# Five weight-chunk buffers in place of three, with half the scratch for GpSimd's DMA descriptors

**Profiler page.** One profiled execution on the slowest core, in us unless ns is written; L12 is line 12 of the kernel. 1 busy time (PEld: TensorE's weight loads), 2 busy tenths in 40 slices (PEclk: granted clock), 3 DMA queues, 4 the chain that ended last, 5 costly groups with the idle time before them and its releaser, 6 DMA issues.

```text
span 3064.0 us, 28135 instructions
## 1 busy us (share of the span) xinstructions
PE 2658.1 (87%) x7653; PEld 1314.3 (43%) x7653; DVE 2092.9 (68%) x5123; ACT 1290.1 (42%) x3718; POOL 1192.4 (39%) x1104
## 2 busy tenths in 40 slices
PE   7898999999998887888899878887899977777877
PEld 6665555555544442333354434332444432222222
DVE  2546666787676666777766776777666777677666
ACT  1113344656444443445443444445444444444444
POOL 2002443434443433443443344444444444444442
PEclk9999999999999999999999999999999999999999
DMA  7867999999999999999999999999999999999998
GB/s 280 314 247 276 413 409 420 413 385 388 420 402 420 420 421 389 422 420 390 421 421 420 391 394 409 421 421 388 420 419 419 416 418 417 419 406 416 413 421 341
DMA packets 183690, 1214.97 MB, mean 397 GB/s; under 512 B 20738, under 2 KB 21262, under 8 KB 50021
## 3 DMA queue, kind: packets, MB, share of 16 engines
q0 software_dynamic: 155904, 1124.11, 89.2%
q1 hardware_dynamic: 27629, 89.08, 7.8%
HBM read 1208.47 MB, written 38.37 MB: 407 GB/s over the span
## 4 chain that ended last, share of the span: by engine, by line
DMA 41%; PE 39%; ACT 8%; DVE 8%; issue 3%; POOL 1%; DVEq 0%; ACTq 0%; POOLq 0%
DMA RING<-in_peer_uv,idx 40%; PE PSUM L1117 24%; PE PSUM L833 9%; DVE RING L1716 5%; ACT diag L1286 2%; ACT L1282 2%; ACT gate L1283 1%; ACT L1262 1%; PE PSUM L845 1%; ACT act_h L1282 1%; PE PSUM L815 1%; DMA RING<-in_peer_uv,pidx 1%; DVE H L1328 1%; PE PSUM L1108 1%; PE PSUM L931 1%
## 5 line engine op out<-in xcount | busy, mean ns | idle before, releaser
L1117 PE MATMUL PSUM<-RING,diag 128*128 128x512 f32 (+1 forms) x4160 | 2008.1, 619 | 353.9 <-ACT diag L1286 350.3
L784 POOL DMA_INDIRECT RING<-in_peer_uv,idx x1024 | 1142.4, 1116 | 1630.0 <-PE PSUM L1117 1523.9
L1716 DVE CUSTOM_DVE_ANT_0 RING<-RING,H 128x1024 f32<-128x1024 f32 x1032 | 1264.1, 1225 | 746.8 <-DMA RING<-in_peer_uv,idx 738.8
L1117 PEld LDWEIGHTS PSUM<-RING,diag 128*128 128x128 f32 (+1 forms) x4160 | 753.7, 192 | 1445.7 <-ACT diag L1286 798.6
L1282 ACT ACTIVATE act_h<-dots 128x1 f32<-128x1 f32 x1040 | 208.0, 200 | 1082.4 <-DVE dots L1716 1080.8
L1286 ACT ACTIVATE diag<-ident,gate 128x128 f32<-128x128 f32 x1024 | 411.1, 402 | 40.1 <-PE PSUM L1117 6.8
L833 PE MATMUL PSUM<-HT,WCH 128*128 128x264 f32 (+1 forms) x1664 | 405.4, 391 | 9.2 <-DMA WCH<-in_w_in_ab 8.2
L833 PEld LDWEIGHTS PSUM<-HT,WCH 128*128 128x128 f32 x1664 | 318.6, 194 | 114.1 <-issue 63.4
L1283 ACT ACTIVATE gate<-act_h,ex 128x1 f32<-128x1 f32 x1024 | 301.5, 294 | 33.2
L1282 ACT ACT_TABLE_LOAD x92 | 118.0, 1283 | 7.6 <-DVE dots L1716 6.0
L1162 ACT ACTIVATE YT<-PSUM 128x264 f32<-128x264 f32 (+2 forms) x68 | 27.0, 397 | 176.8 <-PE PSUM L833 168.6
(11 more groups left out here) (213 smaller groups left out, 1427.9 us busy)
## 6 DMA issues: line engine op xcount, KB each, us to landing
WCH<-in_peer_wq SPq DMA_DIRECT2D x64, 512.0 KB, 7.9
WCH<-in_w_in_ab SPq DMA_DIRECT2D x48, 512.0 KB, 8.2
RING<-in_peer_uv,idx POOLq DMA_INDIRECT x1024, 12.6
out_win_k_sample<-in_state_win_k POOLq DMA_DIRECT2D x8, 2016.0 KB, 10.8
out_win_v_sample<-in_state_win_v POOLq DMA_DIRECT2D x8, 2016.0 KB, 9.4
WCH<-in_w_out_ab SPq DMA_DIRECT2D x16, 512.0 KB, 7.8
X<-in_x_prompt SPq DMA_DIRECT2D x4, 512.0 KB, 12.1
RING<-in_state_win_k SPq DMA_DIRECT2D x8, 256.0 KB, 5.7
```

What stands on the lines that cost most here:

```text
L784: pool.indirect_dma_start(rows[:, use % SLOTS, :], None, peer_uv.rearrange("l e n -> (l e) n"), bass.IndirectOffsetOnAxis(ap=at, axis=0),) ...
L1117: last = nc.tensor.matmul(PSUM[0:out_n, accumulator(n) + half, :], diag[:, use % DIAGS, 0:out_n], rows[:, use % SLOTS, D + half * 512:D + ...
L1716: V.tensor_tensor_reduce(out=u, in0=u, in1=row, scale=1.0, scalar=0.0, op0=ALU.mult, op1=ALU.add, accum_out=dots[:, tau % SETS, k:k + 1]). ...
```

**Timings so far.**

| what | value |
|---|---|
| time, median of 3 | 3061.72 us (3061.52 to 3066.41) |
| profiled execution, its own time | 3065.96 us |
| its span | 3064.0 us |
| TensorE busy | 2658.1 us (87%) |
| VectorE busy | 2092.9 us (68%) |
| ScalarE busy | 1290.1 us (42%) |
| GpSimd busy | 1192.4 us (39%) |
| DMA queue of GpSimd | 1124.11 MB, 89.2% of the 16 DMA engines' time |
| hardware DMA queue | 89.08 MB, 7.8% |
| chain that ended last | DMA 41%, TensorE 39%, ScalarE 8%, VectorE 8% |
| first gather | 263.2 us |
| last load of a weight chunk | 2403.4 us |

**Reference program.**

```python
def peer_ffn(h, wq, subkeys, u_tab, v_tab):
    ...
    def retrieve(hb):
        q = (hb @ wq).astype(jnp.float32).reshape(chunk, PEER_HEADS, 2, PEER_HALF)
        s = jnp.einsum('nhcd,hckd->nhck', q, sk)
        sv, si = lax.top_k(s, PEER_TOPK)
        ...
        act = jax.nn.gelu(jnp.einsum('nd,nhkd->nhk', hb, u_tab[expert]).astype(jnp.float32), approximate=False)
        return jnp.einsum('nhk,nhkd->nd', (g * act).astype(hb.dtype), v_tab[expert])
```

**Change tried.** The scratch is 8192 bytes of each partition in place of the default 16384. A weight chunk takes 4 KB of each partition, and there are five buffers in place of three.

```diff
 WC = P
-NW = 3
+NW = 5
 BT = T // 2
...
-    nc = _bacc.Bacc("TRN2", target_bir_lowering=False, num_devices=1)
+    nc = _bacc.Bacc("TRN2", target_bir_lowering=False, num_devices=1, dynamic_dma_scratch_size=8192)
```

**After the run.** Change in run time: -0.44%.

| | time, median | lowest to highest |
|---|---|---|
| before, in the same comparison | 3066.8 us (6 runs) | 3061.5 to 3069.2 |
| after | 3050.4 us (6 runs) | 3048.2 to 3058.0 |

The ratio is 0.9956 (95% interval 0.9941 to 0.9971): 0.44% faster, 13.5 us at 3066.8 us (9 to 18 us). It is the ratio of the means, 3052.0 and 3065.6 us; the two medians lie 16.4 us apart, and single executions scatter by 8 to 10 us. The profiled executions differ by less, 3064.0 to 3056.0 us of span; the one of after was the slowest of its six.

The account below looks back on a forecast made before the run. The DMA engines were taken to bound the kernel from about 300 us to the end, TensorE to pace the opening; 5 us there plus 2 us for chunks loaded early made 3061.7 - 7 = about 3055 us, range 3048 to 3066.

Parts of the forecast that it names:

- none of their own in the DMA-bound part: From about 300 us to the end: same bytes, TensorE waits for no weight chunk, so deeper buffers gain nothing directly.
- the waits to come from busy DMA engines: Opening: TensorE stood 8.2 us for input-projection and 0.6 us for output-projection chunks, requested three places ahead, while DMA was busy.
- The mis-sized term: Opening, some 260 us before gathers: most of 8.8 us of TensorE chunk waits should go, counted as 5 us.
- The second term: When gathers begin, two more chunks (1.05 MB) lie loaded from idle DMA: 2.5 us less to move later, counted as 2.
- The smaller scratch: Gather descriptors: half of 16 KB holds at least three gathers, 2.1 us each against roughly 2.5 us needed; no cost.
- the way to slower: Gathers: half-size scratch fills, every third gather's 0.94 us descriptor work is uncovered, 326 us, about 3388 us; chance of slower 0.11.

**Why the prediction was right in its direction, and which term was too small.**

The main cause: with three buffers TensorE stood 8.2 us in the opening, before the first gather, for weight chunks whose loads shared the DMA engines with the attention cache's copies; with five it stood 1.7 us there. The first gather came 8.3 us earlier (263.2 to 254.9 us). In the traces of both kernels the DMA engines are 0.99 to 1.01 busy in every long window from 306 to 3020 us, so what starts earlier also ends earlier, but for gaps of some 3 us each way that differ between executions. Measured in all: 13.5 us less (9 to 18 us), ratio 0.9956, against 7 us forecast. In absolute time the forecast came closer, 3055 us against a measured 3050.4, but that is luck: it was counted from 3061.7 us, the median of the first three executions, while the six in the comparison have 3066.8 us.

- The forecast put the gain in the opening and gave deeper buffers none of their own in the DMA-bound part. That held. Loading chunks five ahead in the opening only gave a ratio of 0.9968 (0.9957 to 0.9980); five ahead only after the first gathers gave 1.0002 (0.9988 to 1.0015).
- It took the waits to come from busy DMA engines. That held: with three buffers and most of the first four cache copies left out, no wait for a chunk of the input projection was left, the median chunk load in the opening landed in 3.5 us in place of 7.4, and the kernel was 11 us faster (7 to 16 us). The Trainium skill, "DMA: Bandwidth & Descriptors", section "Queues, rings and completion order", says that each DMA engine takes turns, a packet at a time, among the queues that have work; these landing times agree. With those copies left out five buffers still brought the first gather 6.4 us ahead of three, which kept a 2.0 us wait for a chunk of the output projection and had a lower granted clock after it (0.83 against 0.91 from 205 to 245 us), so these four copies are not the whole of it.
- The mis-sized term is the opening's: "But later links on ScalarE and VectorE may absorb some, and the 1 MB more at the start delays the small convolution rows; I count 5 us." Nothing of it was seen to be absorbed: the first gather came 8.3 us earlier in the first pair of traces, and 8.1 and 9.8 us earlier in two kernels with five ahead in the opening, measured together with three buffers. Over all traces with the copies whole, three buffers began to gather at 256.5 to 263.2 us and five in the opening at 246.7 to 254.9 us. The start did come a little later: the first projection began at 17.39 to 18.44 us in four traces with five chunks loaded at the start, and at 17.12 to 17.58 us in four with three, 0.6 us apart in the mean; whether the extra megabyte does this was not tried. The gain is what is left after it.
- Time was also lost behind the waits. In the trace of before, TensorE's granted clock was 0.93 in the first 77 us and 1.00 with five buffers. After the 6.35 us wait, 16 matmuls took 6.85 us, with the clock at 0.57 from 50 to 58 us; 16 of the same shape at 1.00 took 3.78 us. In two more traces with three buffers, after waits of 5.3 and 5.8 us, they took 5.43 us. Without its waits, the first projection took 32.3 us in before and 30.3 us with five buffers. The term counted the waits alone.
- The second term, 1.05 MB at 413 GB/s for 2.5 us, counted as 2, held: over the 52 gathers around the last chunk loads the changed kernel was 2.5 us quicker than three buffers with the small scratch. With five ahead in the opening only, this step was absent (0.4 us); with five ahead only later it appeared (2.9 us), but the time showed no gain.
- The smaller scratch was forecast to cost nothing, and the way to slower was that it would fill. With three buffers and 8 KB the ratio was 0.9995 (0.9983 to 1.0007), the median issue of a gather stayed at 937 ns, and the 1024 issues summed to 1146.1 us against 1142.4. How many gathers the half can hold, which the forecast put at three or more, no run shows. The Trainium skill, "SBUF — State Buffer", section "SBUF size: 192, 224, or 256?", counts 16 KiB of each partition as taken by this scratch; here half of it served seven slots of 1 MB gathers.

The two parts read from traces, 8.1 to 8.3 us and 2.5 us, make about 11 us. The measured gain of 13.5 us lies 2.5 us above; its interval, 9 to 18 us, includes 11. The first profiled pair shows 8.0 us at the end, because one gather near 400 us came some 4 us late in that execution; in a second trace of the changed kernel nothing was lost there, and another 3 us went elsewhere. What makes these gaps stays open.

**What to carry to other kernels.**

A kernel bound by DMA for nine tenths of its time can still be shortened in the tenth that isn't: with five chunks ahead in the opening only, the DMA-bound part began 9.8 us earlier in the trace and 9.8 us (6 to 13 us) came off the time. Prefetch depth pays where a consumer waits for a load that other traffic slows, and bytes moved ahead paid 2.5 us in the trace when they travelled while the DMA engines had room; moved inside the full stretch they showed no gain (ratio 1.0002). Memory set aside by default is worth testing by itself: here half of the descriptor scratch could be taken at no cost that showed.

**What the runs showed that was not expected.**

With five buffers the chunk loads took longer and the kernel was faster. Chunk loads issued from 15 to 77 us in the second trace of the changed kernel, issue to landing:

```profile
DMA to landing us min/median/max: 3.4/15.4/23.2
```

That is a median of 15.4 us against 7.4 us with three buffers and the small scratch, but each load is asked for two chunks earlier. A load's landing time says little without the time at which its data is needed.

The opening of one and the same kernel is not of fixed length: with three buffers the first gather came at 263.2, 256.5 and 256.7 us in three traces, with TensorE's granted clock at 0.91 and 0.93 in the windows 77 to 153 us and 153 to 230 us of the first of them, and at 0.93 and 0.98 in the other two.
